# Attention on Trainium2: the division of a step's output in two halves, at the end of the next step

## The chip, the cores and the metric

The kernel runs on the 8 cores of one Trainium2 chip. Every core does the same program on its own 256 of the 2048 tokens. The time is that of the slowest core, in device microseconds, and the median of the runs counts. Engines: TensorE (PE), VectorE (DVE), ScalarE (ACT), GpSimd (POOL) and SyncE (SP), which only issues transfers here.

## What is computed

One encoder block: an attention mixer and a pooling mixer read the same normalised stream, their outputs are normalised and projected, and a gated feed-forward part follows. The part that matters here:

```python
def attend_block(qb, k, v):
    qg = qb.reshape(B, Tq, N_KV_HEADS, KV_GROUP, HEAD_DIM)
    s = jnp.einsum('bqkgd,bskd->bkgqs', qg, k) * (HEAD_DIM ** -0.5)
    p = jax.nn.softmax(s, axis=-1)
    o = jnp.einsum('bkgqs,bskd->bqkgd', p, v)
    return o.reshape(B, Tq, D_ATTN)
...
attn = rmsnorm(gqa_bidirectional(q, k, v), attn_out_norm[l])
pool = rmsnorm(multiscale_pool(u, w_pool[l]), pool_scale[l])
h_res = h_res + jnp.concatenate([attn, pool], axis=-1) @ w_out[l]
h_res = h_res + (silu(gu[..., :D_FF]) * gu[..., D_FF:]) @ w_ffn_down[l]
```

All of it is float32. The kernel keeps that precision by splitting each operand of a matmul into a high and a low part and adding three products.

## The kernel before, in words

A first part (`project`) makes keys, values, queries and the pooling branch's input for all tokens. The second part (`attend_and_feed`) is where the change lies. It is written by hand, engine by engine: each engine has its own list of instructions, in the order of its code, and semaphores between them. Nothing is reordered; the order of the work is the order of the loops in the five blocks.

Attention goes in four steps (`STEPS`), numbered 0 to 3: two blocks of 128 queries by two groups of four heads. A step runs over 17 key tiles `kt` of 128 keys (the last has 16). In a tile PE makes the scores of four heads at once (L919, L920: two matmuls of 512 columns), ACT takes the exponent (L1080) and its high part (L65), DVE or POOL makes the low part (`low`, L785), and five tiles later (`LAG`) PE multiplies with the values (L928 to L930: three matmuls). A count (`on_pool`) says which low parts POOL makes; DVE makes the others.

The exponent needs each query's maximum ahead of its step. So in steps 0 to 2 PE also scores the next step's queries in eight chunks (L894, at the tiles in `CHUNK_AT`), and DVE takes a maximum of each (L1203). The chunks use two pairs of banks, so a chunk waits for the maximum two chunks earlier. After them come a short maximum of the last keys (L1208), the maximum over all (L1214), a subtraction (L1216), PE's turn of the result (L907) and the low part of the queries (L1220). The last step has no next step; in it PE does the pooling map, DVE copies its result (L1301), ACT and DVE split it (y, L65 and L1249), POOL squares it, and the first tile of output weights is split (L65, L1256).

The values of a step end in tile 4 of the next. ACT then copies the sums (`output`, oT, L1094), whose upper half of rows holds the denominators. DVE divides: `normalise(s)` makes one reciprocal of 64x512 (L1226) and two products (L1230) into `o_sb`. It stands in the next step at tile 6 (`OUT_AT - 1`), ahead of that tile's low part. The last step's division, `normalise_last(j)`, comes after the loop in two halves of two heads (L1239, L1243), behind DVE's cuts of weight tiles 1 and 2 (`split_w`, L1256). Then ACT squares the outputs (L1130), PE sums the squares over columns (L987), and the output projection's attention half follows; its pooling half fills PE around these sums. POOL makes the low parts of weight tiles 3 and 4 (`POOL_CUTS`, L859).

Of the kernel before, what the change touches and what calls it, by code (L numbers as in the profile page):

```python
# [24 lines left out]
ALU = mybir.AluOpType  # L25
# [3 lines left out]
P = 128  # L29
# [4 lines left out]
HEADS, KV, HD = 8, 2, 64  # L34
# [12 lines left out]
OWN = SEQ // CORES  # L47
# [7 lines left out]
NKT = NT + 1  # L55
# [595 lines left out]
def attend_and_feed(nc, m, a):  # L651
# [12 lines left out]
    OUT_AT, TAIL_AT, Q2_AT = 7, 8, 15  # L664
    POOL_FROM = 8
    FIRST_AT = 10
    MAP_AT, Y_COPY_AT, Y_HI_AT, Y_SQ_AT = 1, 2, (4, 5, 6, 7), (4, 7, 10)
    STEPS = CT * KV
    VALUES, MISC = m.VALUES, 7

    HI = 4
# [10 lines left out]
    LAST = GROUPS // 2  # L682

    with ExitStack() as ctx:
        sem = lambda n: ctx.enter_context(nc.semaphore(n))
        ident, ps, q_raw, eps, ones = m.ident, m.ps, m.q_raw, m.eps, m.ones
        with ExitStack() as attention:
# [14 lines left out]
            oT = sb("oT", [P, W])  # L702
            rden = sb("rden", [HD, W])
# [47 lines left out]
        last_rden, last_o = sem("f_last_rden"), sem("f_last_o")  # L751
# [17 lines left out]
        def on_pool(n):  # L769
            return n >= POOL_FROM and n % 2 == 0  # L770

# [66 lines left out]
        def _(pool):  # L838
# [231 lines left out]
        def _(act):  # L1070
# [19 lines left out]
            def output(s):  # L1090
                act.wait_ge(valued, NKT * (s + 1))
                if s:
                    act.wait_ge(o_done, s)
                act.copy(oT[:], ps[:, VALUES, :]).then_inc(oT_done, 1)  # L1094
# [62 lines left out]
            act.wait_ge(last_o, 2)  # L1157
# [41 lines left out]
        def _(dve):  # L1199
# [23 lines left out]
            def normalise(s):  # L1223
                qt, g = s // KV, s % KV
                dve.wait_ge(oT_done, s + 1)
                dve.reciprocal(rden[:], oT[HD:P, :]).then_inc(rden_done, 1)  # L1226
                dve.wait_ge(rden_done, s + 1)
                for odd in range(2):
                    pairs = lambda x: x.rearrange("p (h o n) -> p h o n", o=2, n=P)[:, :, odd, :]
                    last = dve.tensor_tensor(m.o_sb[odd * HD:(odd + 1) * HD, 2 * g:2 * g + 2, qt * P:(qt + 1) * P],  # L1230
                                             pairs(oT[0:HD, :]), pairs(rden[:]), ALU.mult)
                last.then_inc(o_done, 1)

            def normalise_last(j):

                two = slice(j * OWN, (j + 1) * OWN)
                if j == 0:
                    dve.wait_ge(oT_done, STEPS)
                dve.reciprocal(rden[:, two], oT[HD:P, two]).then_inc(last_rden, 1)  # L1239
                dve.wait_ge(last_rden, j + 1)  # L1240
                for odd in range(2):
                    head = slice((2 * j + odd) * P, (2 * j + odd + 1) * P)
                    last = dve.tensor_tensor(m.o_sb[odd * HD:(odd + 1) * HD, LAST + j, OWN - P:OWN], oT[0:HD, head],  # L1243
                                             rden[:, head], ALU.mult)
                last.then_inc(last_o, 1)
# [38 lines left out]
            def step(s):  # L1284
                og, prepare = 1 - s % KV, s + 1 < STEPS
                for kt in range(NKT):
                    if prepare and kt + 1 in CHUNK_AT:
                        chunk_maximum(s + 1, og, CHUNK_AT.index(kt + 1))
                    if kt == OUT_AT - 1 and s:
                        normalise(s - 1)  # L1290
# [6 lines left out]
                    if not on_pool(NKT * s + kt):  # L1297
                        low(dve.tensor_tensor, dve, s, kt)
                    if s == STEPS - 1 and kt == Y_COPY_AT:
                        dve.wait_ge(y_done, 1)  # L1300
                        dve.tensor_copy(y_sb[:], ps[:, 0:2, :].rearrange("p b (g n) -> p (b g) n", n=OWN)).then_inc(y_copied, 1)  # L1301
# [15 lines left out]
            normalise_last(0)  # L1317
            normalise_last(1)
# [211 lines left out]
```

## Time and profile before

| | us |
|---|---|
| median of 3 runs | 476.91 (476.05 to 476.98) |
| profiled execution | 481.58 |
| its span, slowest core (7) | 479.8 |
| spans of the eight cores | 475.4 to 479.8 |
| PE busy, core 7 | 437.2 (91%) |
| DVE busy | 309.3 (64%) |
| ACT busy | 263.0 (55%) |
| POOL busy | 166.2 (35%) |

Times in a profile are those of one execution, measured from the start of each core's own span. The four attention steps of core 7 lie between about 129 and 248 us; the feed-forward part fills PE from about 285 to the end. Busy shares are averages over stages that differ, so the stretches below are read one by one. The granted clock is the share of TensorE's full speed.

### The profile page before, as it was taken

To read this page: it belongs to the slowest core of one execution; us is meant where nothing else is said; L and a number is where in the kernel's file an instruction comes from. 1 tells how busy PE (TensorE), PEld (TensorE's weight loads), DVE (VectorE), ACT (ScalarE), POOL (GpSimd) and SP (SyncE) were. 2 spreads that over 40 slices of the span, in tenths; PEclk is the share of its full clock that TensorE was granted. 3 is DMA by queue.
4 is the path that set the end of the run, shared out by engine and by line. 5 is a ranking of instruction groups with operands and counts; after the bars stand their busy time and mean duration, and the time that the engine had idled before them with its cause. 6 is when DMAs were issued, how large, how long until landed. Compare 5 with 4: busy or idle time off the path is not lost.

```text
span 479.8 us, 7388 instructions; the slowest of 8 cores (475.4 to 479.8 us)
## 1 busy us (share of the span) xinstructions
PE 437.2 (91%) x2888; PEld 394.6 (82%) x2888; DVE 309.3 (64%) x405; ACT 263.0 (55%) x431; POOL 166.2 (35%) x154
## 2 busy tenths in 40 slices
PE   3779789985799999999798989999999999999994
PEld 2579689973387787777578989999999999999993
DVE  5367677875685595774869966555555655555542
ACT  4496477725077767668594654444444444444441
POOL 0034767864844344335544422112121121212101
PEclk9989978875578888888699989999999999999995
DMA  7899985002900000000032636555555555553002
GB/s 211 251 327 331 330 280 214 2 0 54 319 3 1 0 0 2 0 1 0 19 114 88 194 114 219 180 183 206 179 177 190 198 184 176 184 201 100 1 2 87
DMA packets 20931, 63.87 MB, mean 133 GB/s; under 512 B 3072, under 2 KB 4096, under 8 KB 20000
## 3 DMA queue, kind: packets, MB, share of 16 engines
q1 hardware_dynamic: 20896, 63.40, 41.1%
q8 instruction: 23, 0.38, 0.3%
q14 instruction: 12, 0.10, 0.1%
HBM read 62.34 MB, written 1.05 MB: 132 GB/s over the span
## 4 chain that ended last, share of the span: by engine, by line
PE 62%; DVE 11%; issue 2%; ACT 1%; POOL 0%; ACTq 0%; POOLq 0%
PE ps L70 13%; PE ps L72 13%; PE ps L71 13%; PE ps L894 4%; PE ps L928 3%; PE ps L919 3%; PE ps L920 3%; PE ps L930 3%; PE ps L929 3%; DVE mx L1203 2%; DVE rden L1226 1%; DVE p_lo L785 1%; PE ps L1062 1%; DVE o_sb L1230 1%; DVE rden L1239 1%
## 5 line engine op out<-in xcount | busy, mean ns | idle before, releaser
L871 POOL TENSOR_TENSOR silu<-silu,rs 128x256 f32<-128x256 f32 x22 | 31.0, 1409 | 150.8 <-ACT silu L1178 150.8
L1080 ACT ACTIVATE probs<-ps 128x512 f32<-128x512 f32 (+1 forms) x68 | 40.5, 596 | 43.4 <-PE ps L920 43.3
L785 POOL TENSOR_TENSOR p_lo<-probs,p_hi 128x512 fp32r<-128x512 f32 (+1 forms) x30 | 39.0, 1301 | 65.6 <-ACT p_hi L65 65.6
L1203 DVE TENSOR_REDUCE mx<-ps 128x1 f32<-128x1024 f32 x32 | 38.8, 1221 | 17.8 <-PE ps L894 17.6
L65 ACT ACTIVATE rounded<-ws_raw 128x1024 fp32r<-128x1024 f32 x33 | 34.7, 1055 | 25.2 <-PE ps L72 25.1
L785 DVE TENSOR_TENSOR p_lo<-probs,p_hi 128x512 fp32r<-128x512 f32 (+1 forms) x38 | 28.8, 761 | 22.9 <-ACT p_hi L65 22.8
L65 ACT ACTIVATE p_hi<-probs 128x512 fp32r<-128x512 f32 (+1 forms) x68 | 42.0, 623 | 0.0
L70 PE MATMUL ps<-wkv_hi,rounded 128*128 128x256 f32 x112 | 34.8, 310 | 0.0
L928 PE MATMUL ps<-p_hi,v_hi 128*128 128x512 f32 (+1 forms) x68 | 31.6, 464 | 3.1 <-DVE p_lo L785 3.0
L71 PE MATMUL ps<-wkv_lo,rounded 128*128 128x256 f32 x112 | 34.1, 304 | 0.0
L72 PE MATMUL ps<-wkv_hi,x_lo 128*128 128x256 f32 x112 | 34.0, 304 | 0.0
L65 ACT ACTIVATE k_st<-ws_raw 128x1024 fp32r<-128x1024 f32 x19 | 20.1, 1056 | 23.5 <-PE ps L72 23.5
L919 PE MATMUL ps<-q_hi,k_st 128*128 128x512 f32 (+1 forms) x68 | 31.3, 460 | 0.8 <-DVE q_lo L1220 0.8
L65 ACT ACTIVATE v_lo<-ws_raw 128x1024 fp32r<-128x1024 f32 x18 | 19.0, 1058 | 23.1 <-PE ps L72 23.1
L1256 DVE TENSOR_TENSOR k_st<-ws_raw,k_st 128x1024 fp32r<-128x1024 f32 x19 | 23.3, 1224 | 12.7 <-ACT k_st L65 12.7
L65 ACT ACTIVATE v_hi<-ws_raw 128x1024 fp32r<-128x1024 f32 x18 | 19.1, 1059 | 21.8 <-PE ps L72 21.6
L920 PE MATMUL ps<-q_lo,k_one 65*128 65x512 f32 (+1 forms) x68 | 30.5, 448 | 0.0
L1256 DVE TENSOR_TENSOR v_hi<-ws_raw,v_hi 128x1024 fp32r<-128x1024 f32 x18 | 22.7, 1263 | 12.0 <-ACT v_hi L65 12.0
L1256 DVE TENSOR_TENSOR rounded<-ws_raw,rounded 128x1024 fp32r<-128x1024 f32 x18 | 22.0, 1223 | 12.7 <-ACT rounded L65 12.7
L1256 DVE TENSOR_TENSOR w_over_u<-ws_raw,v_lo 128x1024 fp32r<-128x1024 f32 x17 | 21.9, 1288 | 12.7 <-ACT v_lo L65 12.7
L929 PE MATMUL ps<-p_hi,v_lo 128*64 128x512 f32 (+1 forms) x68 | 29.7, 437 | 0.0
L930 PE MATMUL ps<-p_lo,v_hi 128*128 128x512 f32 (+1 forms) x68 | 29.7, 437 | 0.0
(260 smaller groups left out, 1560.6 us busy)
## 6 DMA issues: line engine op xcount, KB each, us to landing
ws_raw<-in_w_stream SPq DMA_DIRECT2D x74, 512.0 KB, 3.4
x_tok<-in_x_tok SPq DMA_DIRECT2D x16, 512.0 KB, 10.6
ws_raw<-in_x_rest SPq DMA_DIRECT2D x7, 1024.0 KB, 15.5
ws_raw<-in_w_qu SPq DMA_DIRECT2D x16, 256.0 KB, 9.2
x_own<-in_x_own SPq DMA_DIRECT2D x4, 288.0 KB, 7.6
q_raw<-in_w_kv SPq DMA_DIRECT2D x2, 512.0 KB, 11.8
out_x<-y_out SPq DMA_DIRECT2D x3, 256.0 KB, 3.0
rope<-in_rope SPq DMA_DIRECT2D x1, 720.0 KB, 20.7
```

The source lines that it names most:

```text
L65: return act.activation(hi, src, ACT.Copy, scale=scale)
L70: pe.matmul(out, st_hi, mv_hi, start=start, stop=False)
L71: pe.matmul(out, st_hi, mv_lo, start=False, stop=False)
L72: return pe.matmul(out, st_lo, mv_hi, start=False, stop=stop)
L785: subtract(p_lo[0:r, n % RING, :], probs[0:r, n % P_RING, :], p_hi[0:r, n % RING, :].bitcast(F32), ALU.subtract).then_inc(pool_lo_done if ...
L919: pe.matmul(ps[0:r, bank, :], m.k_st[:, g, keys], q_hi[:, g, :], start=True, stop=False)
L920: pe.matmul(ps[0:r, bank, :], k_one[:, g, keys], q_lo[:, g, :], start=False, stop=True).then_inc(scored, 1)
L928: pe.matmul(ps[:, VALUES, :], m.v_hi[0:r, g, kt, :], hi, start=kt == 0, stop=False)
L929: pe.matmul(ps[0:HD, VALUES, :], m.v_lo[0:r, g, kt, :], hi, start=False, stop=False)
L930: pe.matmul(ps[:, VALUES, :], m.v_hi[0:r, g, kt, :], lo, start=False, stop=kt == NKT - 1).then_inc(valued, 1)
L1203: dve.tensor_reduce(mx[:, g, h, half:half + 1], ps[:, 2 * half:2 * half + 2, :].rearrange("p b n -> p (b n)"), AX.X, ALU.max).then_inc(chu ...
L1256: dve.tensor_tensor(w_lo[w % HI], m.w_raw[:, w % RAW, :], w_hi[w % HI].bitcast(F32), ALU.subtract).then_inc(w_lo_done, 1)
```

## The change

`normalise(s, j)` replaces both functions: each call divides two of the four heads, with a reciprocal of 64x256 and two products of 64x128. In steps 1 and 2 the halves stand after the low parts of tiles 14 and 16 (`OUT_AT`), in step 3 after tiles 13 and 15 (`LAST_OUT_AT`), where DVE has no low part of its own. The last step's own division still comes after the loop. `o_done` now counts two for each step. From step 1 on, POOL makes the low parts of the tiles in `POOL_AT`; step 0 is as it was. The tiles of the last step at which ACT makes y's high parts are spread from 4, 5, 6, 7 to 5, 7, 9, 11, and DVE's low parts with them. POOL's cut of weight tile 4 waits for the last division.

```diff
-    OUT_AT, TAIL_AT, Q2_AT = 7, 8, 15
+    TAIL_AT, Q2_AT = 8, 15
+    OUT_AT, LAST_OUT_AT = (14, 16), (13, 15)
     POOL_FROM = 8
+    POOL_AT = (0, 2, 5, 7, 9, 11, 13, 15)
-    MAP_AT, Y_COPY_AT, Y_HI_AT, Y_SQ_AT = 1, 2, (4, 5, 6, 7), (4, 7, 10)
+    MAP_AT, Y_COPY_AT, Y_HI_AT, Y_SQ_AT = 1, 2, (5, 7, 9, 11), (4, 7, 10)
...
         def on_pool(n):
-            return n >= POOL_FROM and n % 2 == 0
+            return n % 2 == 0 and n >= POOL_FROM if n < NKT else n % NKT in POOL_AT
...
             for w in POOL_CUTS:
+                if w == HI:
+                    pool.wait_ge(o_done, 2 * STEPS)
                 pool.wait_ge(w_hi_done, w + 1)
...
             def output(s):
                 act.wait_ge(valued, NKT * (s + 1))
                 if s:
-                    act.wait_ge(o_done, s)
+                    act.wait_ge(o_done, 2 * s)
...
-            act.wait_ge(last_o, 2)
+            act.wait_ge(o_done, 2 * STEPS)
...
-            def normalise(s):
+            def normalise(s, j):
                 qt, g = s // KV, s % KV
-                dve.wait_ge(oT_done, s + 1)
-                dve.reciprocal(rden[:], oT[HD:P, :]).then_inc(rden_done, 1)
-                dve.wait_ge(rden_done, s + 1)
-                for odd in range(2):
-                    pairs = lambda x: x.rearrange("p (h o n) -> p h o n", o=2, n=P)[:, :, odd, :]
-                    last = dve.tensor_tensor(m.o_sb[odd * HD:(odd + 1) * HD, 2 * g:2 * g + 2, qt * P:(qt + 1) * P],
-                                             pairs(oT[0:HD, :]), pairs(rden[:]), ALU.mult)
-                last.then_inc(o_done, 1)
-            def normalise_last(j):
                 two = slice(j * OWN, (j + 1) * OWN)
                 if j == 0:
-                    dve.wait_ge(oT_done, STEPS)
-                dve.reciprocal(rden[:, two], oT[HD:P, two]).then_inc(last_rden, 1)
-                dve.wait_ge(last_rden, j + 1)
+                    dve.wait_ge(oT_done, s + 1)
+                    if s:
+                        dve.wait_ge(o_done, 2 * s)
+                dve.reciprocal(rden[:, two], oT[HD:P, two]).then_inc(rden_done, 1)
+                dve.wait_ge(rden_done, 2 * s + j + 1)
                 for odd in range(2):
                     head = slice((2 * j + odd) * P, (2 * j + odd + 1) * P)
-                    last = dve.tensor_tensor(m.o_sb[odd * HD:(odd + 1) * HD, LAST + j, OWN - P:OWN], oT[0:HD, head],
+                    last = dve.tensor_tensor(m.o_sb[odd * HD:(odd + 1) * HD, 2 * g + j, qt * P:(qt + 1) * P], oT[0:HD, head],
                                              rden[:, head], ALU.mult)
-                last.then_inc(last_o, 1)
+                last.then_inc(o_done, 1)
...
-                    if kt == OUT_AT - 1 and s:
-                        normalise(s - 1)
...
                     if not on_pool(NKT * s + kt):
                         low(dve.tensor_tensor, dve, s, kt)
+                    out_at = OUT_AT if prepare else LAST_OUT_AT
+                    if kt in out_at and s:
+                        normalise(s - 1, out_at.index(kt))
...
-            normalise_last(0)
-            normalise_last(1)
+            normalise(STEPS - 1, 0)
+            normalise(STEPS - 1, 1)
```

The lines of the changed kernel stand a few off: low parts of p L785 are L787 there, maxima L1203 are L1207, the reciprocal is L1235 and its products L1239, the split of weights on DVE L1252.

The first place is DVE's list in step 2. Before, from the low part of tile 1 on (p_lo are low parts, mx maxima of chunks, rden and o_sb the division):

```order
L785 TENSOR_TENSOR p_lo<-probs,p_hi 128x512
L1203 TENSOR_REDUCE mx<-ps 128x1 x2
L785 TENSOR_TENSOR p_lo<-probs,p_hi 128x512
L1203 TENSOR_REDUCE mx<-ps 128x1
L785 TENSOR_TENSOR p_lo<-probs,p_hi 128x512
L1203 TENSOR_REDUCE mx<-ps 128x1
L1226 RECIPROCAL rden<-oT 64x512
L1230 TENSOR_TENSOR o_sb<-oT,rden 64x2x128 x2
L785 TENSOR_TENSOR p_lo<-probs,p_hi 128x512
L1203 TENSOR_REDUCE mx<-ps 128x1
L1208 TENSOR_REDUCE mx<-ps 128x4
L1203 TENSOR_REDUCE mx<-ps 128x1
```

Now, from the end of step 1 (after the queries' low part q_lo) to the second and third maximum of step 2:

```order
L1224 TENSOR_TENSOR q_lo<-ps,q_hi 65x512
L787 TENSOR_TENSOR p_lo<-probs,p_hi 128x512
L1235 RECIPROCAL rden<-oT 64x256
L1239 TENSOR_TENSOR o_sb<-oT,rden 64x128 x2
L787 TENSOR_TENSOR p_lo<-probs,p_hi 16x512
L1235 RECIPROCAL rden<-oT 64x256
L1239 TENSOR_TENSOR o_sb<-oT,rden 64x128 x2
L1207 TENSOR_REDUCE mx<-ps 128x1
L787 TENSOR_TENSOR p_lo<-probs,p_hi 128x512
L1207 TENSOR_REDUCE mx<-ps 128x1 x2
```

The division has left the place between two maxima and stands in two pieces around the low part of the 16 last keys, ahead of the next step's first maximum.

The second place is the last step and what follows it on DVE (`rounded` is y's low part at L1249 and L1245 and a weight tile at L1256 and L1252, k_st and v_hi are weight tiles). Before:

```order
L1226 RECIPROCAL rden<-oT 64x512
L1230 TENSOR_TENSOR o_sb<-oT,rden 64x2x128 x2
L785 TENSOR_TENSOR p_lo<-probs,p_hi 128x512
L1249 SCALAR_TENSOR_TENSOR rounded<-y_sb,g_mix,rounded 128x256 x2
L785 TENSOR_TENSOR p_lo<-probs,p_hi 128x512
L1249 SCALAR_TENSOR_TENSOR rounded<-y_sb,g_mix,rounded 128x256
L785 TENSOR_TENSOR p_lo<-probs,p_hi 128x512
L1256 TENSOR_TENSOR rounded<-ws_raw,rounded 128x1024
L785 TENSOR_TENSOR p_lo<-probs,p_hi 128x512 x2
L785 TENSOR_TENSOR p_lo<-probs,p_hi 16x512
L1256 TENSOR_TENSOR k_st<-ws_raw,k_st 128x1024
L1256 TENSOR_TENSOR v_hi<-ws_raw,v_hi 128x1024
```

Now, from the first weight tile on:

```order
L1252 TENSOR_TENSOR rounded<-ws_raw,rounded 128x1024
L787 TENSOR_TENSOR p_lo<-probs,p_hi 128x512
L1245 SCALAR_TENSOR_TENSOR rounded<-y_sb,g_mix,rounded 128x256
L1235 RECIPROCAL rden<-oT 64x256
L1239 TENSOR_TENSOR o_sb<-oT,rden 64x128 x2
L787 TENSOR_TENSOR p_lo<-probs,p_hi 128x512
L1235 RECIPROCAL rden<-oT 64x256
L1239 TENSOR_TENSOR o_sb<-oT,rden 64x128 x2
L787 TENSOR_TENSOR p_lo<-probs,p_hi 16x512
L1252 TENSOR_TENSOR k_st<-ws_raw,k_st 128x1024
L1252 TENSOR_TENSOR v_hi<-ws_raw,v_hi 128x1024
```

Both halves of step 2's division now stand between the low part of tile 12 and that of the 16 last keys, with the low part of tile 14 between them.

## Rows read from the trace of the kernel before

**Rows 1.** Span and mean granted TensorE clock of each core, two of the eight

```profile
core 6: 477.6 us, clock 0.904
...
core 7: 479.8 us, clock 0.887
```

**Rows 2.** Windows of core 0: length, busy PE, PEld, DVE, ACT, POOL, granted clock, DMA

```profile
192.00:195.00 3.00, 2.98 (x11) 1.52 (x9) 2.39 (x3) 1.76 (x4) 1.27 (x1) 0.81 0.00 0
...
198.00:201.00 3.00, 3.00 (x17) 2.43 (x16) 2.97 (x4) 2.23 (x4) 1.28 (x1) 1.00 0.00 0
```

**Rows 3.** The same view, core 0, in steps 2 and 3

```profile
192.40:221.40 29.00, 27.66 (x122) 19.89 (x122) 19.78 (x24) 20.49 (x38) 11.47 (x9) 0.97 0.00 1
221.40:234.40 13.00, 9.39 (x38) 6.48 (x38) 11.31 (x10) 10.28 (x22) 9.94 (x7) 0.98 0.00 0
```

**Rows 4.** The same view, core 7, the same stretches and the next

```profile
192.40:221.40 29.00, 28.82 (x116) 21.51 (x115) 19.16 (x22) 19.08 (x35) 10.53 (x9) 0.81 0.00 1
221.40:234.40 13.00, 10.00 (x36) 6.89 (x35) 11.31 (x9) 11.38 (x22) 9.26 (x8) 0.82 0.00 0
234.40:240.20 5.80, 5.75 (x14) 4.17 (x15) 3.52 (x6) 2.19 (x4) 1.27 (x1) 0.50 0.17 56
```

**Rows 5.** Timeline of PE, core 7: start, length, operation, [idle before, releaser]

```profile
204.36 0.43 PE L919 MATMUL ps<-q_hi,k_st 128*128 128x512 f32 x1
...
205.94 0.43 PE L920 MATMUL ps<-q_lo,k_one 65*128 65x512 f32 x1
...
234.45 0.79 PE L928 MATMUL ps<-p_hi,v_hi 128*128 128x512 f32 x1 [3.03 <-DVE p_lo L785]
...
240.73 0.40 PE L928 MATMUL ps<-p_hi,v_hi 128*128 128x512 f32 x1
...
242.59 0.40 PE L919 MATMUL ps<-q_hi,k_st 128*16 128x512 f32 x1
...
255.59 1.99 PE L987 MATMUL ps<-sq_mix,ones 128*128 128x256 f32 x8 [1.68 <-ACT sq_mix L1130]
```

**Rows 6.** Timeline of DVE, core 7, around the division in step 2

```profile
199.52 3.35 DVE L1226 RECIPROCAL rden<-oT 64x512 f32<-64x512 f32 x1
...
204.63 0.69 DVE L785 TENSOR_TENSOR p_lo<-probs,p_hi 128x512 fp32r<-128x512 f32 x1
205.24 1.22 DVE L1203 TENSOR_REDUCE mx<-ps 128x1 f32<-128x1024 f32 x1
```

**Rows 7.** Timeline of DVE, core 7, in step 3 and at the last division

```profile
227.88 3.35 DVE L1226 RECIPROCAL rden<-oT 64x512 f32<-64x512 f32 x1
...
233.30 1.10 DVE L785 TENSOR_TENSOR p_lo<-probs,p_hi 128x512 fp32r<-128x512 f32 x1
...
235.72 0.47 DVE L1249 SCALAR_TENSOR_TENSOR rounded<-y_sb,g_mix,rounded 128x256 fp32r<-128x256 f32 x1
...
247.35 1.20 DVE L1256 TENSOR_TENSOR v_hi<-ws_raw,v_hi 128x1024 fp32r<-128x1024 f32 x1
248.63 1.75 DVE L1239 RECIPROCAL rden<-oT 64x256 f32<-64x256 f32 x1
250.41 0.89 DVE L1243 TENSOR_TENSOR o_sb<-oT,rden 64x128 f32<-64x128 f32 x2
...
253.11 1.97 DVE L1243 TENSOR_TENSOR o_sb<-oT,rden 64x128 f32<-64x128 f32 x2
```

**Rows 8.** Timeline of POOL, core 7, beside the last division

```profile
252.27 2.37 POOL L859 TENSOR_TENSOR rounded<-ws_raw,rounded 128x1024 fp32r<-128x1024 f32 x1 [1.42 <-ACT rounded L65]
```

**Rows 9.** Timeline of ACT, core 7, in step 3

```profile
225.06 0.58 ACT L1080 ACTIVATE probs<-ps 128x512 f32<-128x512 f32 x1
225.54 0.62 ACT L65 ACTIVATE p_hi<-probs 128x512 fp32r<-128x512 f32 x1
226.06 0.50 ACT L65 ACTIVATE rounded<-y_sb,g_mix 128x256 fp32r<-128x256 f32 x1
...
231.16 1.05 ACT L65 ACTIVATE rounded<-ws_raw 128x1024 fp32r<-128x1024 f32 x1
```

More of the change, by code:

```diff
@@ L750, in attend_and_feed @@
         w_hi_done, w_lo_done, w_used, pool_cut = sem("f_w_hi_done"), sem("f_w_lo_done"), sem("f_w_used"), sem("f_pool_cut")
-        last_rden, last_o = sem("f_last_rden"), sem("f_last_o")
         mix_hi_done, mix_lo_done = sem("f_mix_hi_done"), sem("f_mix_lo_done")
```

## The prediction, as it was put on record

> **What bounds the kernel now.** I read the spans of the cores first, then windows of one step each, then the timelines of PE, DVE, POOL and ACT around the places where PE is not busy.
>
> The spans [rows 1] show that core 7 ends last, at 479.8 us; the profiled execution took 481.58, so some 1.8 lie around the span. The median of the runs is 476.91, that is 4.7 lower: the sum below is made against 479.8 and then carried over with care.
>
> In the windows of core 7 [rows 4] the reader sees that step 2 keeps PE busy for 28.82 of 29.00, and that step 3 does not: 10.00 of 13.00. Core 0 [rows 3] loses more in step 2 (27.66 of 29.00, 1.3 idle) and 3.6 in the same stretch of step 3. The cause stands in the timelines. In step 3 PE stands still for 3.03 until a low part of DVE (L785) is there [rows 5]. DVE had been at the division since 227.88: one reciprocal of 3.35 over 64x512, two products behind it, and only at 233.30 the low part that PE wants [rows 7]. When PE starts again, its granted clock is 0.50, the lower of the two levels (1.2 GHz), and 14 matmuls take 5.75 [rows 4]. In step 2 the same division (3.35 at 199.52) stands ahead of a low part and of a maximum at 205.24 [rows 6], whose bank PE waits for on core 0.
>
> How fast PE goes differs by stretch. Six matmuls of 512 columns on core 7 go from 204.36 to 205.94, 0.263 each at a granted 0.81; eight go from 240.73 to 242.59, 0.232 each at full clock [rows 5]. The granted 0.81 lies between the two levels, 1.2 and 2.4 GHz. Core 0 goes from 0.81 to 1.00 between 192 and 198 [rows 2], core 7 only after 221 [rows 4].
>
> The end of the attention has a second place. The last division's second pair of products takes 1.97 [rows 7]; POOL's cut of a weight tile runs from 252.27 to 254.64 [rows 8], and the pair ends 0.44 after it. The first pair took 0.89. PE waits 1.68 for the squares made from these products before it can do its column sums [rows 5].
>
> **The change part by part.**
>
> *The division leaves the middle of the step.* It becomes two halves of two heads. A half's price is shown: 1.75 for the reciprocal of 64x256 [rows 7], and 0.56 for its pair of products if POOL does not hold them (1.97 less the 1.41 that I put down to POOL; the 0.44 that is left after POOL's end is the lower bound, 1.97 the upper). That is 2.3 a half, 4.6 a step, against some 5 now. DVE's work is the same; its place is new.
>
> In steps 1 and 2 the halves stand behind the low parts of tiles 14 and 16 and ahead of the next step's first maximum. What is queued behind: the maxima (1.22 each), whose bank PE wants again two maxima later, and the low part of tile 16, which PE reads five tiles later. A tile of PE is five matmuls (1.16 at full clock, 1.31 at 0.81) and two more with a chunk of maxima (0.46 or 0.53). From q's low part on DVE owes 0.69 + 2.3 + 0.69 + 2.3 = 6.0, some 2 us after PE begins tile 15, so 8.0, and the first maximum ends at 9.2. PE wants that bank for its third chunk, in tile 4 of the next step: tiles 15, 16, 0 to 3 with three extra pairs and the scores of tile 4 are 6 x 1.31 + 3 x 0.53 + 0.53 = 10.0 at 0.81, where the trace has core 0 and core 7 at that moment. It is hidden with 0.8 to spare, less what POOL takes from two pairs of products. Step 3 has no maxima, so nothing stands behind the second transition. Gain in step 2: the idle time of now, 0.2 on core 7 and 1.3 on core 0.
>
> *Step 3.* The low parts no longer wait: 3.0 on core 7, 3.6 on core 0. With the pause goes the lower clock on core 7: 14 matmuls at 0.232 are 3.25, 5.75 now, gain 2.5. What is late next is ACT: its exponent, high part and y part follow each other at 0.48, 0.52 and about 0.40 [rows 9], 1.0 a tile without y, and in tiles 4 to 11 it also has four y parts, a copy of about 0.5, like its other rows of 512 columns, and a weight tile of 1.05: 8 x 1.0 + 1.6 + 0.5 + 1.05 = 11.2, against 8 x 1.16 = 9.3 of PE at full clock or 10.5 at 0.81. PE may run about 1.1 ahead (two score banks). I take 0.7 lost on core 0 and nothing on core 7; the bounds are nothing and 1.9. That y's parts move from tiles 4 to 7 to 5, 7, 9, 11 is in this count.
>
> *The end of step 3.* Here the halves become a wait. The low part of tile 12 can be made some 1.8 after PE begins tile 13 (0.46 of scores, then ACT's two rows). From there DVE owes 0.69, a y part of 0.47, a half, 0.69, a half, and the low part of tile 16: 1.8 + 0.69 + 0.47 + 2.3 + 0.69 + 2.3 + 0.69 = 8.9. PE reaches that low part after tiles 13 to 16, two short sums and twelve matmuls: 4.64 + 0.24 + 2.78 = 7.7. So PE waits 1.2, for the first time here, and DVE still has two weight cuts of 1.20 [rows 7] before the last division: 11.3, where PE's last matmuls (0.7) and ACT's copy of the output (0.6, like its other rows of 512 columns, and a hand-over) would have let it start at 9.1. The loss is 2.2. Bounds: nothing, if the part of tile 12 comes early and y's is already made; 5.0, if both pairs of products meet POOL and take 1.97 as in [rows 7].
>
> *GpSimd.* It makes eight low parts in each of steps 1 to 3, where it made 8, 9, 8: one goes to DVE, 0.69 in step 2, which stands in the sums above. POOL's second cut now waits for the last division. Behind it on POOL stand the additions to the output's base, which wait for DVE anyway; for the cut itself wait PE's attention half, which comes after the sums and two halves more, and the SP queue's load of the tile eight further on, which the feed-forward half wants much later: both covered. The last division keeps its pairs: 1.97 and 0.89 become 0.56 each, 1.7 off the chain, and PE's 1.68 in front of the sums shows that the chain is the path there.
>
> **The sum.** Core 7: 0.2 + 3.0 + 2.5 - 2.2 + 1.7 = 5.2, to 474.6. Core 6, which has the late clock of core 7 without its lower level: 0.2 + 3.0 - 2.2 + 1.7 = 2.7, from 477.6 to 474.9 [rows 1]; I take core 7's idle times for it. Core 0: 1.3 + 3.6 - 0.7 - 2.2 + 1.7 = 3.7. The feed-forward half behind it shifts as it is. So the slowest core falls by about 4.9 here; in the runs shown, whose slowest core has less of the lower clock to lose, between 2.7 and 4.9. I take 3.9: **473.0 us**.
>
> **The rivals.**
>
> *The clock stays at 0.81.* If a denser PE keeps the granted clock at 0.81 to the end of the attention, cores like core 0 lose what they have now. From 196 on there are 11 tiles of step 2 and 17 of step 3, five matmuls of 512 columns each, and some 33 more for chunks, the pooling map and the last values: 173 x 0.031 = 5.4; ACT's 0.7 and 1.4 of the end wait go with it. 3.7 - 5.4 + 2.1 = 0.4 gained: 476.5, no change. Against it: core 0 rose to 1.00 while its PE was busy for 2.98 and 3.00 of 3.00 [rows 2], before any pause. The Trainium skill (TensorE: Matmul & The Clock Gate, Part 1) says that a current limiter takes a die to 13/16 while three of its cores run dense matmuls, and holds it while the load lasts. By that rule this rival would be the forecast; core 0's rows do not agree with its last part.
>
> *The end of step 3 gets worse than what is removed.* The place is DVE's queue from tile 12 on. If both pairs of products are held by POOL's low parts of tiles 13 and 15, the loss is 5.0 instead of 2.2; PE's pause there goes from 1.2 to over 3, and behind the pause of 3.03 the trace has the clock at 0.50 [rows 4, 5], another 2.5. Then 3.9 - 2.8 - 2.5 is 1.4 lost: 478.3, slower. For it: POOL's low parts come every second tile and DVE's products have been seen behind POOL. Against it: a reciprocal of 1.75 lies ahead of each pair, longer than a low part of POOL, so the two meet only by chance. With the pairs held but the pause under 3: 1.1 gained, 475.8.
>
> *No wait at the end.* If the halves slip between the low parts, the 2.2 stay: 6.1 gained, 470.8. For it: DVE has no maxima in step 3.
>
> **How the numbers follow.** Forecast 0.55; no wait at the end 0.15; held pairs without the clock 0.08, at the border; the clock stays at 0.81 0.10; slower 0.12. The bound of 0.2%, about 0.95 us, is what a measurement of this kernel can tell from no change. Faster: 0.55 + 0.15 + half of 0.08 = 0.74; same: 0.10 + 0.04 = 0.14; slower 0.12. The range goes from 469.5 (core 7's 5.2 with the 2.2 kept) to 476.5, the case of the clock; the slower case and half a tail are left out.
>
> **What would show it.** In the profile after: no reciprocal of 64x512; PE without a pause over 0.3 in steps 1 and 2, and none in the middle of step 3; a pause of 1 to 2 ahead of the last value matmuls, released by DVE's low part of 16 rows; the last division's pairs at about 0.6 and PE's wait for the squares shorter; granted clock 1.00 on most cores in steps 2 and 3, and no 0.50 before the last value matmul. I am wrong if the maxima now hold PE at the start of step 2, if the last pause is over 3 us, or if the granted clock stays at 0.81.

## The result, and the profile after

The changed kernel takes 474.21 us (median of 6 runs, of which five lie between 473.40 and 475.27), the kernel before 476.95 (6 runs) beside it on the same chip. The ratio is 0.9942, 95% interval 0.9919 to 0.9965: 2.7 us faster, where 3.9 were forecast. The parts of that 2.7 are not the forecast's: more came back than was reckoned, and more was lost. The sixth run took 507.01 with one die at a lower clock, and on two of the chips used for the experiments one die had a lower clock in every kernel, so for the six kernels timed there the spans of the other die's four cores are compared (medians are given, and the ratios are those of the means).

All eight cores now end between 469.8 and 472.2, where the profile of before had them from 475.4 to 479.8 [rows 1]. The view of the cores:

```profile
core 2: 469.8 us, clock 0.949
...
core 7: 472.2 us, clock 0.940
```

In steps 1 and 2 PE hardly stands still. The windows of core 7 (length, PE busy and its instructions, granted clock, DMA):

```profile
158.00:187.00 29.00, 28.86 (x127) 1.00 0.00 1
187.00:216.00 29.00, 28.67 (x129) 1.00 0.00 1
216.00:229.00 13.00, 12.76 (x54) 1.00 0.04 6
229.00:234.40 5.40, 1.65 (x6) 1.00 0.22 85
234.40:240.20 5.80, 4.03 (x9) 0.55 0.00 0
```

The third row answers to the 3.0 us pause of [rows 4, 5]: it is gone from the middle of step 3. The last two rows are new: PE busy for 1.65 of 5.40 us, and behind that a mean clock of 0.55. The timeline of PE on core 7 gives the waits:

```profile
229.24 0.49 PE L932 MATMUL ps<-p_hi,v_hi 128*128 128x512 f32 x1 [0.48 <-DVE p_lo L787]
...
235.99 0.80 PE L932 MATMUL ps<-p_hi,v_hi 128*128 128x512 f32 x1 [5.10 <-DVE p_lo L787]
236.58 0.63 PE L933 MATMUL ps<-p_hi,v_lo 128*64 128x512 f32 x1
...
239.09 0.79 PE L932 MATMUL ps<-p_hi,v_hi 16*128 16x512 f32 x1 [0.18 <-DVE p_lo L787]
```

PE wants the low part of tile 14 and gets it 5.10 us late; then matmuls of 512 columns follow each other at about 0.43 instead of 0.23. What DVE did meanwhile, core 7:

```profile
225.16 2.33 DVE L1252 TENSOR_TENSOR rounded<-ws_raw,rounded 128x1024 fp32r<-128x1024 f32 x1
227.41 1.77 DVE L787 TENSOR_TENSOR p_lo<-probs,p_hi 128x512 fp32r<-128x512 f32 x1
229.11 1.53 DVE L1245 SCALAR_TENSOR_TENSOR rounded<-y_sb,g_mix,rounded 128x256 fp32r<-128x256 f32 x1
230.68 1.75 DVE L1235 RECIPROCAL rden<-oT 64x256 f32<-64x256 f32 x1
232.46 2.75 DVE L1239 TENSOR_TENSOR o_sb<-oT,rden 64x128 f32<-64x128 f32 x2
235.24 0.69 DVE L787 TENSOR_TENSOR p_lo<-probs,p_hi 128x512 fp32r<-128x512 f32 x1
...
243.17 0.58 DVE L1239 TENSOR_TENSOR o_sb<-oT,rden 64x128 f32<-64x128 f32 x2
...
245.57 0.58 DVE L1239 TENSOR_TENSOR o_sb<-oT,rden 64x128 f32<-64x128 f32 x2
```

And POOL beside it:

```profile
225.11 1.29 POOL L787 TENSOR_TENSOR p_lo<-probs,p_hi 128x512 fp32r<-128x512 f32 x1 [0.16 <-ACT p_hi L65]
227.12 1.51 POOL L787 TENSOR_TENSOR p_lo<-probs,p_hi 128x512 fp32r<-128x512 f32 x1 [0.72 <-ACT p_hi L65]
229.06 1.30 POOL L787 TENSOR_TENSOR p_lo<-probs,p_hi 128x512 fp32r<-128x512 f32 x1 [0.43 <-ACT p_hi L65]
232.43 2.34 POOL L863 TENSOR_TENSOR w_over_u<-ws_raw,v_lo 128x1024 fp32r<-128x1024 f32 x1 [2.06 <-ACT v_lo L65]
```

Read the two together: each time POOL starts just ahead of a DVE instruction that reads two tiles of SBUF, and DVE's ends only after POOL's. The cut of weight tile 0 takes 2.33 (1.20 in [rows 7]), the low part of tile 12 1.77 (0.69), the y part 1.53 (0.47), the half's pair of products 2.75 (0.58 at the last division). None of the DVE rows from 225.16 to 235.24 has idle time ahead of it: the queue is late throughout. From 227.41 to the end of tile 14's low part, 235.93, it is 8.5 us.

A measure of each step that all kernels share is the time from ACT's copy of one step's output (oT) to the next. Core 7 of the changed kernel, timeline of ACT:

```profile
162.07 0.59 ACT L1098 COPY oT<-ps 128x512 f32<-128x512 f32 x1 [0.24 <-PE ps L934]
...
188.13 0.59 ACT L1098 COPY oT<-ps 128x512 f32<-128x512 f32 x1 [0.55 <-PE ps L934]
...
213.44 0.58 ACT L1098 COPY oT<-ps 128x512 f32<-128x512 f32 x1
...
240.77 0.58 ACT L1098 COPY oT<-ps 128x512 f32<-128x512 f32 x1 [8.43 <-PE ps L934]
```

The differences are 26.06, 25.31 and 27.33: the last step is the longest, though it has no maxima. All kernels of this study in this measure, one core each, of the four compared where only four are, in us ("rest": from the last copy to the end of the span):

| kernel | step 1 | step 2 | step 3 | rest |
|---|---|---|---|---|
| before, profiled again | 30.04 | 26.99 | 23.80 | 232.4 |
| changed | 26.06 | 25.31 | 27.33 | 231.4 |
| e2 halves early in step 3 | 26.04 | 25.32 | 21.69 | 230.4 |
| e3 before, POOL's cut waits | 30.07 | 26.98 | 23.79 | 229.6 |
| e4 halves early everywhere | 29.47 | 27.64 | 21.69 | 233.0 |
| e5 changed, POOL's first cut waits | 26.05 | 25.32 | 25.15 | 231.5 |
| e6 changed, old rule of POOL | 26.05 | 25.20 | 27.34 | 231.4 |
| e7 as e2, weight tile 0 late | 26.07 | 25.30 | 20.13 | 232.6 |
| e8 changed, y at its old place | 26.07 | 25.29 | 23.16 | 231.3 |
| e9 as e7, weight tile 2 later still | 26.07 | 25.31 | 20.13 | 233.8 |
| e10 as e9, y later | 26.07 | 25.33 | 20.69 | 234.7 |

The rest varies between the cores of one profile: 230.1 to 233.1 for before (median 231.5), 230.7 to 231.7 for the changed kernel (231.3), 229.2 to 231.0 for e2 (230.3).

### The profile page after: what moved, and what is told of

It is laid out like the page before. It is cut to its first block, busy times and chain, and to the rows that moved or that the text cites. A ratio compares the mean times of both kernels' runs of the same rounds, so it can differ in the third digit from the quotient of the medians.

```text
span 472.2 us, 7401 instructions; the slowest of 8 cores (469.8 to 472.2 us)
## 1 busy us (share of the span) xinstructions
PE 424.2 (90%) x2888; PEld 380.7 (81%) x2888; DVE 313.1 (66%) x415; ACT 262.4 (56%) x431; POOL 166.7 (35%) x153
## 4 chain that ended last, share of the span: by engine, by line
PE 65%; DVE 8%; issue 2%; ACT 1%; POOL 0%; POOLq 0%; ACTq 0%
PE ps L70 14%; PE ps L72 14%; PE ps L71 14%; PE ps L898 4%; PE ps L923 3%; PE ps L924 3%; PE ps L932 3%; PE ps L933 3%; PE ps L934 3%; DVE mx L1207 1%; DVE p_lo L787 1%; DVE rden L1235 1%; PE ps L1066 1%; DVE o_sb L1239 1%; DVE v_hi L1252 1%
## 5 line engine op out<-in xcount | busy, mean ns | idle before, releaser
L787 POOL TENSOR_TENSOR p_lo<-probs,p_hi 128x512 fp32r<-128x512 f32 (+1 forms) x29 | 37.8, 1304 | 50.0 <-ACT p_hi L65 50.0
L1207 DVE TENSOR_REDUCE mx<-ps 128x1 f32<-128x1024 f32 x32 | 38.6, 1218 | 14.5 <-PE ps L898 14.4
L787 DVE TENSOR_TENSOR p_lo<-probs,p_hi 128x512 fp32r<-128x512 f32 (+1 forms) x39 | 29.9, 771 | 13.6 <-ACT p_hi L65 13.3
L70 PE MATMUL ps<-wkv_hi,rounded 128*128 128x256 f32 x112 | 32.8, 293 | 2.8 <-DVE x_lo L400 1.6
L932 PE MATMUL ps<-p_hi,v_hi 128*128 128x512 f32 (+1 forms) x68 | 29.0, 427 | 6.2 <-DVE p_lo L787 5.8
L71 PE MATMUL ps<-wkv_lo,rounded 128*128 128x256 f32 x112 | 32.2, 287 | 0.0
L72 PE MATMUL ps<-wkv_hi,x_lo 128*128 128x256 f32 x112 | 32.0, 286 | 0.0
L1252 DVE TENSOR_TENSOR k_st<-ws_raw,k_st 128x1024 fp32r<-128x1024 f32 x19 | 23.2, 1224 | 12.7 <-ACT k_st L65 12.7
L1252 DVE TENSOR_TENSOR rounded<-ws_raw,rounded 128x1024 fp32r<-128x1024 f32 x18 | 23.1, 1285 | 12.7 <-ACT rounded L65 12.7
L1252 DVE TENSOR_TENSOR v_hi<-ws_raw,v_hi 128x1024 fp32r<-128x1024 f32 x18 | 22.7, 1264 | 12.1 <-ACT v_hi L65 12.0
L1252 DVE TENSOR_TENSOR w_over_u<-ws_raw,v_lo 128x1024 fp32r<-128x1024 f32 x17 | 21.9, 1290 | 12.7 <-ACT v_lo L65 12.7
L923 PE MATMUL ps<-q_hi,k_st 128*128 128x512 f32 (+1 forms) x68 | 28.7, 423 | 0.8 <-DVE q_lo L1224 0.8
L924 PE MATMUL ps<-q_lo,k_one 65*128 65x512 f32 (+1 forms) x68 | 27.8, 409 | 0.0
L933 PE MATMUL ps<-p_hi,v_lo 128*64 128x512 f32 (+1 forms) x68 | 27.4, 403 | 0.0
L934 PE MATMUL ps<-p_lo,v_hi 128*128 128x512 f32 (+1 forms) x68 | 27.4, 403 | 0.0
```

The source lines that it names most:

```text
L70: pe.matmul(out, st_hi, mv_hi, start=start, stop=False)
L71: pe.matmul(out, st_hi, mv_lo, start=False, stop=False)
L72: return pe.matmul(out, st_lo, mv_hi, start=False, stop=stop)
L787: subtract(p_lo[0:r, n % RING, :], probs[0:r, n % P_RING, :], p_hi[0:r, n % RING, :].bitcast(F32), ALU.subtract).then_inc(pool_lo_done if ...
L923: pe.matmul(ps[0:r, bank, :], m.k_st[:, g, keys], q_hi[:, g, :], start=True, stop=False)
L924: pe.matmul(ps[0:r, bank, :], k_one[:, g, keys], q_lo[:, g, :], start=False, stop=True).then_inc(scored, 1)
```

## The experiments

The theory after the result: the change gains by freeing PE of waits in all three steps, and gives most of it back at the end of step 3, where DVE is already late and held by POOL. The rivals: DVE has too much to do in step 3 wherever the halves stand; or the gain is POOL's cut alone.

**The kernel before, profiled again.** No edit.

> The kernel before, unchanged, for another profile. The first one of it had the granted clock at 0.81 up to about 196 us on six cores and up to 230 on two; the profile of the changed kernel has 1.00 on all cores through the attention. If the 0.81 belongs to single executions and not to the kernel, this one shows 1.00 there and takes 476 to 477 us instead of 481.6, with the two pauses of PE still in it: 3 to 3.6 us in the middle of step 3 behind the division (a reciprocal of 64x512, 3.35 us), 1 to 1.4 us in step 2 on most cores. If 0.81 belongs to this kernel, it is there again on most cores, and a part of the gain of the changed kernel is clock.

It took 477.1 us, and the granted clock is 1.00 through the attention but for the stretches behind pauses; the mean clocks of the cores are 0.937 to 0.949. So the 0.81 in the attention belonged to the execution that stood ahead of the prediction, and not to the kernel. At full clock there are more pauses. PE, core 1 (the slowest):

```profile
180.15 0.91 PE L907 MATMUL ps<-ident,q_raw 128*65 128x128 f32 x4 [2.21 <-DVE q_raw L1216]
180.71 0.78 PE L928 MATMUL ps<-p_hi,v_hi 128*128 128x512 f32 x1
...
204.19 0.73 PE L894 MATMUL ps<-k_st,q_hi 128*128 128x512 f32 x2 [0.76 <-DVE mx L1203]
...
208.94 0.65 PE L907 MATMUL ps<-ident,q_raw 128*65 128x128 f32 x4 [0.56 <-DVE q_raw L1216]
...
230.44 0.50 PE L928 MATMUL ps<-p_hi,v_hi 128*128 128x512 f32 x1 [3.37 <-DVE p_lo L785]
```

and the oT copies on ACT, same core:

```profile
162.04 0.59 ACT L1094 COPY oT<-ps 128x512 f32<-128x512 f32 x1 [0.26 <-PE ps L930]
...
192.08 0.59 ACT L1094 COPY oT<-ps 128x512 f32<-128x512 f32 x1 [0.23 <-PE ps L930]
...
219.07 0.58 ACT L1094 COPY oT<-ps 128x512 f32<-128x512 f32 x1
...
242.87 0.59 ACT L1094 COPY oT<-ps 128x512 f32<-128x512 f32 x1 [0.30 <-PE ps L930]
```

Step 1 has a wait of 2.21 for the query row, step 2 has 0.76 and 0.56, step 3 has 3.37. The first of these was not expected: in the profile at 0.81 PE is busy for 28.98 of 29.00 us between 158 and 187 on all eight cores, so DVE had the row ready there. Against this profile the change gains 4.0 in step 1 and 1.7 in step 2, loses 3.5 in step 3 and gains 1.0 behind: 3.1 in span. These are the slowest cores; by the medians of all eight the rest differs by 0.2 only.

**The halves early in step 3.** On the changed kernel:

```diff
-    OUT_AT, LAST_OUT_AT = (14, 16), (13, 15)
+    OUT_AT, LAST_OUT_AT = (14, 16), (5, 8)
```

> The changed kernel, but in step 3 the two halves of the division stand behind key tiles 5 and 8 instead of 13 and 15. Theory 1 (the halves are cheap, the place is wrong: at tiles 13 and 15 DVE is already late from y's low parts, the first weight cut and POOL): PE's pause of 5.1 us ahead of the values of tile 14 falls below 1.5, and the granted clock of 0.50 behind it goes; no pause above 1 us in the middle of step 3; 466 to 470 us, ratio to before 0.977 to 0.988. Rival (DVE has too much to do in step 3 wherever the halves stand): a pause of 3 us or more comes in the middle of step 3 or stays at its end, 473 to 475 us, ratio 0.992 to 0.997, as the changed kernel. The price of being early is that the last tiles of step 2 are divided with y's parts due next: I expect at most 0.5 us.

468.05 us, ratio 0.9782 (0.9745 to 0.9820). Steps 1 and 2 are as they were, step 3 falls from 27.33 to 21.69. PE, core 4, all its waits over 0.3 in step 3:

```profile
227.89 0.50 PE L932 MATMUL ps<-p_hi,v_hi 128*128 128x512 f32 x1 [0.88 <-DVE p_lo L787]
...
231.06 0.50 PE L932 MATMUL ps<-p_hi,v_hi 128*128 128x512 f32 x1 [0.59 <-DVE p_lo L787]
...
233.09 0.50 PE L932 MATMUL ps<-p_hi,v_hi 128*128 128x512 f32 x1 [0.38 <-DVE p_lo L787]
```

No pause reaches 1 us and the clock is 1.00 from 216 to 242. The rival that DVE is too full wherever the halves stand is out: in the changed kernel DVE was idle for 1.32, 1.28 and 1.03 us ahead of three low parts between 216 and 224 (core 7), and the halves fill that. The first of the three:

```profile
217.91 0.73 DVE L787 TENSOR_TENSOR p_lo<-probs,p_hi 128x512 fp32r<-128x512 f32 x1 [1.32 <-ACT p_hi L65]
```

**POOL's cut alone.** The kernel before with one part of the change:

```diff
             for w in POOL_CUTS:
+                if w == HI:
+                    pool.wait_ge(last_o, 2)
```

> The kernel before, with one edit: POOL's second cut of a weight tile waits for the last division, as in the change. If what the change gains is mostly this (POOL no longer beside the last division's products, 1.97 and 0.89 us there, 0.58 each in the profile of the changed kernel), the time falls by 1 to 1.7 us, ratio 0.9964 to 0.998. If the gain is from moving the division, this alone gives less than 0.5 us. My theory is the first figure: 1.2 us, with the rest of the change's gain from the two pauses that go, less the new one.

476.13 us, ratio 0.9970 (0.9946 to 0.9994), that is 1.4 us, between 0.3 and 2.6. The pairs of the last division take 0.86 and 0.58, steps 1 to 3 are unchanged, and PE's wait for the squares falls from 1.68 to 0.26. PE, core 3:

```profile
249.74 1.99 PE L989 MATMUL ps<-sq_mix,ones 128*128 128x256 f32 x8 [0.26 <-ACT sq_mix L1132]
```

So this part alone is worth about half of the change's net gain; but what the steps gain and what they lose are each larger.

**POOL's first cut waits too.** On the changed kernel:

```diff
-                if w == HI:
-                    pool.wait_ge(o_done, 2 * STEPS)
+                pool.wait_ge(o_done, 2 * STEPS if w == HI else 2 * (STEPS - 1))
```

> The changed kernel, but POOL's first cut of a weight tile (2.34 us, beside the first pair of products of the division's half at tile 13, which took 2.75 instead of 0.58) waits until that division is done. Theory 1: PE's pause of 5.1 us ahead of the values of tile 14 falls by about 2.2, to 2.5 to 3.2; with less of the granted clock at 0.50 behind it the time falls by 2 to 5 us against the changed kernel, to 469 to 472, ratio to before 0.984 to 0.990. If POOL's cut is not what holds the pair, the pair still takes over 1.5 us and the ratio stays at 0.992 to 0.997. The cut moves to the end of step 3, where it can meet DVE's own cuts of two weight tiles (1.1 each): up to 1 us lost there.

471.98 us, ratio 0.9869 (0.9839 to 0.9899). The pair at tile 13 and PE's wait behind it, core 2, timelines of DVE and of PE:

```profile
232.90 0.58 DVE L1238 TENSOR_TENSOR o_sb<-oT,rden 64x128 f32<-64x128 f32 x2
```

```profile
234.26 0.80 PE L931 MATMUL ps<-p_hi,v_hi 128*128 128x512 f32 x1 [2.92 <-DVE p_lo L787]
```

The pair falls from 2.75 to 0.58, the pause by the same 2.18, from 5.10 to 2.92: POOL's cut held the pair, and nothing else did.

**Early in steps 1 and 2 as well.** On the changed kernel:

```diff
-    OUT_AT, LAST_OUT_AT = (14, 16), (13, 15)
+    OUT_AT, LAST_OUT_AT = (6, 8), (5, 8)
```

> The changed kernel with both tables set early: in steps 1 and 2 the halves stand behind tiles 6 and 8, among the maxima, and in step 3 behind 5 and 8 (as in the run with only step 3 early, ratio to before 0.978). Theory 1 (in steps 1 and 2 what counts is the place behind the maxima): PE waits again for the query row (1 to 2.2 us, in the profile of the kernel before 2.21 in step 1 and 0.56 in step 2) or for a maximum, 1 to 3 us in both steps together; ratio 0.981 to 0.986. Rival (that the division is cut in two halves is enough, wherever they stand): no wait above 0.5 us in steps 1 and 2, ratio 0.976 to 0.981, as with step 3 early alone.

The slowest of the four cores has a span of 472.9 us (median of 7 runs), the kernel before 475.1 there (11 runs): 0.9940, with an interval from the spread of the runs of 0.9914 to 0.9965. PE, core 6:

```profile
177.87 0.65 PE L911 MATMUL ps<-ident,q_raw 128*65 128x128 f32 x4 [2.21 <-DVE q_raw L1220]
...
207.30 0.65 PE L911 MATMUL ps<-ident,q_raw 128*65 128x128 f32 x4 [2.22 <-DVE q_raw L1220]
```

The wait for the query row is back, in both steps, of the size that the kernel before had in step 1. Cutting the division in two buys nothing here (29.47 + 27.64 for the two steps, 30.04 + 26.99 before); its place behind the maxima does. The cost, 3.4 + 2.3 in the table against e2, is larger than I expected, and so is the ratio. A part of the ratio is not the steps': in the profiled execution core 6 has a clock of 0.95 from 290 to 330, where e6 and e8 have 1.00.

**POOL's old rule.** On the changed kernel:

```diff
-            return n % 2 == 0 and n >= POOL_FROM if n < NKT else n % NKT in POOL_AT
+            return n >= POOL_FROM and n % 2 == 0
```

> The changed kernel with one part undone: GpSimd takes the low parts that it took before (every second one, counted through the steps: tiles 1, 3 to 15 in step 3, 0, 2 to 16 in step 2). Theory 1: this part of the change carries little; in step 3 only tiles 0 to 3 change hands, and the pause of 5 us at the end stays; in step 2 tiles 14 and 16 go to POOL, beside the products of the halves, which costs DVE up to 1 us a step where PE may just wait. Ratio to before 0.990 to 0.998 (the changed kernel has 0.9942). Rival (which low parts POOL makes is what lets the new order work): waits of 1 us and more at the start of steps 2 and 3, ratio 0.998 to 1.005.

471.7 (10 runs) against 475.1: 0.9923 (0.9898 to 0.9948). Every step is within 0.11 of the changed kernel, PE's longest wait is 5.08. This part of the change carries nothing that can be measured.

**y's parts at their old place.** On the changed kernel:

```diff
-    MAP_AT, Y_COPY_AT, Y_HI_AT, Y_SQ_AT = 1, 2, (5, 7, 9, 11), (4, 7, 10)
+    MAP_AT, Y_COPY_AT, Y_HI_AT, Y_SQ_AT = 1, 2, (4, 5, 6, 7), (4, 7, 10)
```

> The changed kernel with one part undone: y's high and low parts stand at tiles 4, 5, 6, 7 of step 3 as before, not at 5, 7, 9, 11. Theory 1 (DVE's queue is late from tile 10 on, and two y parts of 1.5 us stand in it): without them there, PE's pause of 5.1 us ahead of the values of tile 14 falls to 1.5 to 3.5; ratio to before 0.984 to 0.991. Against it stands ACT, which then has four y parts in four tiles: PE waits for it there, up to 1 us. Rival (the halves and POOL's cut alone make the pause, the y parts only fill idle time): pause of 4.5 or more, ratio 0.992 to 0.997.

467.8 (6 runs) against 475.1: 0.9842 (0.9815 to 0.9869). PE, core 6:

```profile
230.33 0.50 PE L932 MATMUL ps<-p_hi,v_hi 128*128 128x512 f32 x1 [1.35 <-DVE p_lo L787]
...
234.21 0.49 PE L932 MATMUL ps<-p_hi,v_hi 16*128 16x512 f32 x1 [2.23 <-DVE p_lo L787]
```

The one pause of 5.10 becomes two, 3.58 together, the clock stays at 1.00 behind them, and step 3 is 4.2 shorter. So moving y's parts to tiles 7, 9 and 11, which the prediction priced on ACT and with 0.47 of DVE, was itself a costly part of the change. The waits were expected at 3.5 at most. ACT makes no wait of note here.

**Weight tile 0 late, then tile 2, then y.** From the kernel with early halves, DVE's cut of tile 0 goes behind the last low part:

```diff
-                    if s == STEPS - 1 and kt - 1 == FIRST_AT:
-                        split_w(0)
...
+            split_w(0)
             split_w(1)
```

> The kernel with the halves of step 3 early, and DVE's cut of weight tile 0 moved from tile 11 of step 3 to behind the last low part. Theory 1 (what is left of PE's wait at the end, 0.88 + 0.59 + 0.38 us, is DVE's queue, and the cut is 1.2 of it): the waits fall to under 0.9 together, the last division starts 0.3 to 1 us earlier or at the same time (the cut now stands ahead of it), ratio to before 0.975 to 0.978. Rival (the waits come from POOL holding DVE's y parts, and the cut would only be in the way of the last division): the division starts 0.5 to 1.2 later, ratio 0.979 to 0.982.

465.5 (6 runs) against 475.1: 0.9791 (0.9766 to 0.9815), no different from e2. The ratio lies at the edge of the rival's range; by the trace the waits of step 3 do fall as the theory had it, to 0.90, and the step to 20.13, but the 1.6 gained is given back behind it. PE, core 6:

```profile
225.59 0.50 PE L932 MATMUL ps<-p_hi,v_hi 128*128 128x512 f32 x1 [0.90 <-DVE p_lo L787]
...
239.32 1.99 PE L991 MATMUL ps<-sq_mix,ones 128*128 128x256 f32 x8 [1.61 <-ACT sq_mix L1134]
...
259.22 0.42 PE L70 MATMUL ps<-h_hi,rounded 128*128 128x256 f32 x1 [0.35 <-DVE h_lo L1277]
```

The wait for the squares is new against e2: three cuts of DVE now stand ahead of the last division.

Then tile 2's cut was moved behind the last division:

```diff
-            split_w(2)
             normalise(STEPS - 1, 0)
             normalise(STEPS - 1, 1)
+            split_w(2)
```

> The kernel with the halves of step 3 early and weight tile 0 cut behind the last low part (462 to 464 us of span on undisturbed cores), and DVE's cut of weight tile 2 moved from ahead of the last division to behind it. There PE waited 1.61 us for the squares made from the last division's products, and the three cuts (1.21 each) stood ahead of that division. Theory 1 (that wait is DVE's queue): it falls to 0.3 to 0.6, nothing else waits, ratio to before 0.972 to 0.977. Rival (DVE is full up to the scaling of the heads, so the cut only moves): PE waits the same 1.2 later, for a weight tile or for the high parts of the mix, ratio 0.977 to 0.981.

On the four cores compared 467.0 (8 runs) against 474.8 of before (10 runs): 0.9844 (0.9803 to 0.9886), above both expectations. The wait for the squares falls from 1.61 to 0.45 as the theory had it, and the next one grows. PE, core 1:

```profile
238.42 1.99 PE L991 MATMUL ps<-sq_mix,ones 128*128 128x256 f32 x8 [0.45 <-ACT sq_mix L1134]
...
259.45 0.42 PE L70 MATMUL ps<-h_hi,rounded 128*128 128x256 f32 x1 [1.28 <-DVE h_lo L1277]
```

The 1.28 was 0.35 in e7, and the granted clock behind it, from 262 to 290, is 0.82 where e7 has 0.89; e7 ran on another chip, so what of that the wait makes is not shown. The rival's mechanism held: DVE is full up to the low parts of the feed-forward input (19.97 us busy of 20.00 between 242 and 262 on this core, and 19.93 of 20.00 from 240 to 260 in e7), and a cut that is moved only moves the wait. But not all of this is work: two weight cuts in that stretch take 1.95 and 2.32, where others take 1.21, beside two additions of POOL (3.55 from 248.80 on). What moving those additions would give was not tried. Last, y's parts in this kernel:

```diff
-    MAP_AT, Y_COPY_AT, Y_HI_AT, Y_SQ_AT = 1, 2, (5, 7, 9, 11), (4, 7, 10)
+    MAP_AT, Y_COPY_AT, Y_HI_AT, Y_SQ_AT = 1, 2, (5, 9, 11, 12), (4, 7, 10)
```

> As the kernel with weight tile 2 cut behind the last division, and y's parts at tiles 5, 9, 11, 12 instead of 5, 7, 9, 11. Theory 1 (the 0.90 us that PE still waits in step 3 for the low part of tile 10 is a y part of 1.4 to 1.5 us queued ahead of it): that wait is gone, ratio 0.001 to 0.002 lower than the run beside it. Rival (the y part only moves to a place where another low part waits for it): the sum of PE's waits in step 3 stays at 0.6 to 1.2, no difference.

467.5 against 474.8: 0.9846 (0.9812 to 0.9880). PE waits 0.39 and 0.63 in step 3 on core 1 in place of 0.88: the rival again. The best that was found is e2, 9.8 us below the kernel before by the medians of its chip, and all that it changes on the changed kernel is where the halves of step 3 stand; e7 is its equal.

## Why the prediction was right in sum and wrong in its parts

*The division leaves the middle of steps 1 and 2: mechanism right, gain too small.* The maxima do not hold PE, as the hand count had it. The timeline of DVE, core 7, at the end of step 1:

```profile
179.34 1.75 DVE L1235 RECIPROCAL rden<-oT 64x256 f32<-64x256 f32 x1
181.12 0.93 DVE L1239 TENSOR_TENSOR o_sb<-oT,rden 64x128 f32<-64x128 f32 x2
...
185.20 1.22 DVE L1207 TENSOR_REDUCE mx<-ps 128x1 f32<-128x1024 f32 x1
```

The halves cost 1.75 + 0.93 and 1.75 + 0.59, and PE is busy 28.86 and 28.67 of 29. The term was 0.2 to 1.3, for step 2 alone. Measured against before at full clock it is 1.7 in step 2 and 2.6 to 4.0 in step 1, depending on the core. The fault is in the first reading: the profile had the clock at 0.81 through step 1 (158 to 187 on all eight cores; [rows 2] show its end on core 0), the second profile, at the time of the timed runs, does not, and the forecast saw that its execution was 4.7 above the median without asking which waits the slower PE was covering: 2.21 at full clock in step 1, none at 0.81.

*Step 3, its middle: right.* The pause of 3.0 to 3.6 is gone. ACT's 0.7 did not come: in the changed kernel PE's only wait on ACT above 0.2 in step 3 is 0.24, and that is for oT.

*The end of step 3: this step failed.* "So PE waits 1.2, for the first time here" became waits of 0.48, 5.10 and 0.18, and the granted clock of 0.50 (236 to 240, core 7) that the forecast ruled out here. The long wait is for tile 14's low part; the forecast had it at the one of 16 rows. By the forecast's own sign, a last pause over 3, it was wrong here. The count put 0.69 + 0.47 + 2.3 + 0.69 = 4.15 from the start of tile 12's low part to the end of tile 14's; it took 8.5. The difference is three held instructions: 1.77 for 0.69, 1.53 for 0.47, 2.75 for 0.56, together 4.3. The last is shown by e5 (2.18 of the pause). That the y part is dear at its new place is shown by e8; that it and the low part were held by POOL is read from the timelines, and no run takes POOL away from these two. Besides, the queue already ran late when tile 12's turn came, for the cut of weight tile 0 (2.33) stood ahead of it; the count let tile 12 begin on time. The forecast for step 3 on a core like core 0 was about 22 (23.84 in the profile it had, less 3.6, with 0.7 and 1.2 added); it is 27.3.

That POOL holds DVE's two-input instructions was on hand: the prediction used it for the last division (1.97 and 0.89, [rows 7, 8]) and for one rival, but gave the meeting at the end of step 3 a small chance because "the two meet only by chance". They do not. POOL's low part starts when ACT's high part is there, and its cut of weight tile 3 when ACT has made that tile's high part; DVE's late queue has no gap, so each of them falls beside a DVE instruction, and with every engine in a fixed order it is the same one on each core. On all eight cores of the changed kernel's profile the four instructions (weight cut, low part, y part, pair) take 2.33, 1.77 or 1.78, 1.52 to 1.54 and 2.75 to 2.79, and the pause is 5.09 to 5.13; e6 has 5.08 to 5.16. What held the pair was not the low part that the rival named, and the second pair took 0.58: it was the cut of weight tile 3, which the forecast did not set beside the halves. The Trainium skill (SBUF — State Buffer, Who interferes with whom) states the contention as a rule: a DVE instruction with two inputs in SBUF contends with a GpSimd instruction that reads SBUF for a pair of ports, which it calls an exclusive lock, and a DVE instruction with at most one input in SBUF, outside the modes that use both ports, does not. The traces agree on both halves: 2.75 beside POOL's cut and 0.58 without it, and in e2 a reciprocal of 1.75, one input, beside a low part of POOL, neither longer than elsewhere. That run's DVE and POOL, core 4:

```profile
217.16 1.75 DVE L1235 RECIPROCAL rden<-oT 64x256 f32<-64x256 f32 x1
```

```profile
217.33 1.30 POOL L787 TENSOR_TENSOR p_lo<-probs,p_hi 128x512 fp32r<-128x512 f32 x1 [0.75 <-ACT p_hi L65]
```

*The last division: right.* Its pairs take 0.58 and 0.58 for 0.89 and 1.97, which is the 1.7 of the forecast; PE's wait of 1.68 is gone. Alone the part is worth 1.4 (e3). In the changed kernel it hardly shows in the rest (0.2 by the medians), for the lower clock of step 3 reaches into it: on core 7 it is 0.50 from 240 to 243 and 0.63 from 243 to 246, and e2, without that clock, has a rest 1.0 shorter.

*The rivals.* The clock at 0.81 did not come: the profile of the changed kernel has 1.00 in steps 1 and 2, and so has the kernel before when profiled again. "The end of step 3 gets worse than what is removed" came true in its pause over 3 and the 0.50 behind it, by other meetings than it named, and not in its time of 478.3, because what is removed was larger too.

*The sum at full clock.* Gains: 2.6 to 4.0 in step 1, 1.7 in step 2, 0.2 (medians) to 1.0 (slowest cores) behind the attention in the two profiles. Loss: 3.5 in step 3, where the old pause of 3.37 went and a worse one came. That is 1.0 to 3.2; the runs say 2.7. The forecast had 3.9, by an error of some 5 in step 3 and one of 3.0 to 5.5 in steps 1 and 2, of the other sign. That the sum came out near is luck.

## What to carry to other kernels

Before a stall is priced from a profile, compare the profiled execution's time and clock with the timed runs: if they differ, the waits can differ too, as the 2.21 for the query row did here, for an engine that runs slower hides the lateness of the others. When work is moved on an engine with a fixed order, list everything that this engine owes in the new stretch, with the durations it has there beside its neighbours and not with its shortest, and put work that nobody waits for where the engine is idle; here step 3 is 5.6 us longer with the same two halves at tiles 13 and 15 than at 5 and 8. And stop when the next engine is full: moving a cut off the path gained 1.6 us in step 3 that came back as a wait of 1.61 behind it, and moving the next one only pushed that wait on.

## What was not expected of the hardware

The same pause was followed by the lower clock, 0.50, on some cores and not on others. In the second profile of before PE waits 2.20 to 2.21 us in step 1 on cores 1, 5 and 7. On core 1 the mean clock from 178 to 184 is 0.72, on cores 5 and 7 it is 1.00: on core 1 the matmuls behind the pause start 0.42 to 0.58 after each other, on core 5 0.23 to 0.32. Core 5, timeline of PE:

```profile
180.59 0.65 PE L907 MATMUL ps<-ident,q_raw 128*65 128x128 f32 x4 [2.21 <-DVE q_raw L1216]
181.00 0.48 PE L928 MATMUL ps<-p_hi,v_hi 128*128 128x512 f32 x1
181.32 0.39 PE L929 MATMUL ps<-p_hi,v_lo 128*64 128x512 f32 x1
```

Step 1 then takes 30.04 on core 1 and 28.67 on core 5 (30.03 to 30.08 on cores 0, 1, 2 and 6, 28.62 to 28.67 on the others): the lower clock adds 1.4 to a pause of 2.2. In e4 the pause of 2.21 in step 1 has it on core 6 (a mean clock of 0.76 from 175 to 182) and the pause of 2.22 in step 2 has not (1.00 from 205 to 212). The pauses of 2.92 (e5) and 5.10 shown above had it, and the two of e8, 1.35 and 2.23 on core 6, had not. What decides between them was not tried.

The 0.81 of the first profile did not come again in the two profiles at full time, of before and of the changed kernel, though PE was denser in the second. Between 290 and 330 PE is busy for 40.00 of 40.00 us on all eight cores of the changed kernel, at a granted 1.00; in e7, on another chip, it is as busy there, at 0.81 on cores 0 to 3 and at 1.00 on cores 4 to 7. The Trainium skill (TensorE: Matmul & The Clock Gate, Part 1) ties 13/16 to three cores of a die with dense matmuls and says that it is held while the load lasts; cores 0 to 3 of e7 agree with that, the other cores named do not.
